# Two feed-forwards: from the fifth pair, products of 512 columns on a normed operand made by GpSimd

**Profile.** The page is one execution under the profiler, slowest core; times in us unless marked ns, Lnnn a source line. Parts: engine busy times, 40 slices in busy tenths (PEclk is TensorE's granted clock), DMA queues, the critical chain, the costliest instruction groups (busy, mean ns, idle before and its releaser), DMA issues.

```text
span 1223.6 us, 25744 instructions
## 1 busy us (share of the span) xinstructions
PE 1187.5 (97%) x9170; PEld 1139.7 (93%) x9170; DVE 975.9 (80%) x1763; ACT 709.9 (58%) x1097; POOL 33.2 (3%) x62
## 2 busy tenths in 40 slices
PE   9999999999999999999999889999999999999997
PEld 7989999999899999999999888998998999999996
DVE  7877998887998888898888698988985657666566
ACT  6576665556445555565555667877765436545453
POOL 0000000000100010000000000000000000000000
PEclk9999999999999999999999999999999999999999
DMA  7634676664665687666655435457545455655550
GB/s 271 190 104 164 203 236 223 216 213 156 239 231 216 243 293 243 220 211 219 222 194 184 155 133 196 144 177 179 171 154 191 155 194 187 204 188 180 184 185 35
DMA packets 72751, 235.69 MB, mean 193 GB/s; under 512 B 7393, under 2 KB 16097, under 8 KB 72561
## 3 DMA queue, kind: packets, MB, share of 16 engines
q1 hardware_dynamic: 64016, 203.86, 50.0%
q0 software_dynamic: 8528, 30.98, 7.4%
q10 hardware_dynamic: 144, 0.02, 0.0%
HBM read 233.73 MB, written 1.09 MB: 192 GB/s over the span
## 4 chain that ended last, share of the span: by engine, by line
PE 85%; DVE 11%; ACT 2%; issue 2%; DMA 0%; DVEq 0%; SPq 0%; ACTq 0%; PEldq 0%
PE ps L194 27%; PE ps L195 26%; PE ps L196 26%; DVE w_lo L186 3%; DVE arena L1828 1%; PE ps L1540 1%; DMA w_raw<-stream 0%; DVE arena L1880 0%; DVE arena L1789 0%; DVE arena L437 0%; DVE b_lo L1795 0%; PE ps L1210 0%; PE ps L1220 0%; PE ps L552 0%; PE ps L1222 0%
## 5 line engine op out<-in xcount | busy, mean ns | idle before, releaser
L194 PE MATMUL ps<-a_hi,w_hi 128*128 128x256 f32 x1656 | 475.8, 287 | 10.5 <-DVE w_lo L186 3.9
L186 DVE TENSOR_TENSOR w_lo<-w_raw,w_hi 128x1024 fp32r<-128x1024 f32 x381 | 460.7, 1218 | 11.0 <-ACT w_hi L181 5.1
L195 PE MATMUL ps<-a_lo,w_hi 128*128 128x256 f32 x1656 | 469.0, 283 | 0.0
L196 PE MATMUL ps<-a_hi,w_lo 128*128 128x256 f32 x1656 | 468.9, 283 | 0.0
L181 ACT ACTIVATE w_hi<-w_raw 128x1024 fp32r<-128x1024 f32 x381 | 390.6, 1048 | 28.2 <-PE ps L196 24.5
L194 PEld LDWEIGHTS ps<-a_hi,w_hi 128*128 128x128 f32 x1656 | 317.9, 192 | 17.7 <-issue 12.7
L195 PEld LDWEIGHTS ps<-a_lo,w_hi 128*128 128x128 f32 x1656 | 318.1, 192 | 0.4
L196 PEld LDWEIGHTS ps<-a_hi,w_lo 128*128 128x128 f32 x1656 | 318.0, 192 | 0.0
L194 PE MATMUL ps<-b_hi,w_hi 128*128 128x256 f32 x672 | 191.2, 284 | 5.5 <-DVE b_lo L906 4.1
L196 PE MATMUL ps<-b_hi,w_lo 128*128 128x256 f32 x672 | 190.1, 283 | 0.0
L195 PE MATMUL ps<-b_lo,w_hi 128*128 128x256 f32 x672 | 190.0, 283 | 0.0
(11 more groups left out here) (278 smaller groups left out, 1434.4 us busy)
## 6 DMA issues: line engine op xcount, KB each, us to landing
w_raw<-stream SPq DMA_DIRECT2D x381, 512.0 KB, 3.7
arena<-ada POOLq DMA_DIRECT2D x48, 512.0 KB, 5.1
c_hi<-cum_rows POOLq DMA_DIRECT2D x4, 1024.0 KB, 8.6
arena<-x SPq DMA_DIRECT2D x2, 512.0 KB, 4.4
con<-consts SPq DMA_DIRECT2D x1, 1024.0 KB, 5.8
arena<-row_cols POOLq DMA_DIRECT2D x2, 512.0 KB, 4.7
out<-arena SPq DMA_DIRECT2D x4, 256.0 KB, 2.2
arena<-c_rows POOLq DMA_DIRECT2D x1, 512.0 KB, 4.0
```

The lines of the kernel that those rows point to most:

```text
L186: dve.tensor_tensor(w_lo[:, s % RING], w_raw[:, s % RING], w_hi[:, s % RING].bitcast(F32), ALU.subtract).then_inc(w_lo_ready, 1)
L194: pe.matmul(o, wh, xh, start=start, stop=False, skip_group_check=shared)
L195: pe.matmul(o, wh, xl, start=False, stop=False, skip_group_check=shared)
L196: return pe.matmul(o, wl, xh, start=False, stop=stop, skip_group_check=shared)
```

**Starting point.**

- time, median of 3 runs (range): 1224.32 us (1223.7 to 1226.62)
- the profiled execution: its own time, its span: 1225.42 us, 1223.6 us
- TensorE matmul busy, share of the span, count: 1187.5 us, 97%, 9170
- VectorE busy: 975.9 us, 80%
- ScalarE busy: 709.9 us, 58%
- GpSimd busy (only issues DMAs): 33.2 us, 3%
- mean DMA rate: 193 GB/s
- chain that ended last: TensorE 85%, VectorE 11%, ScalarE 2%, issue 2%

**Reference program.**

```python
def rms_norm(x, g):
    y = xf * lax.rsqrt(jnp.mean(xf * xf, axis=-1, keepdims=True) + EPS)
    return y * g

def conv_ffn(h, w_up, conv_w, conv_b, w_down):       # h = rms_norm(x, norm_ffn_g)
    u = h @ w_up                                     # 256x1024 @ 1024x5632
    up = jnp.pad(u, ((0, 0), (CONV_W - 1, 0), (0, 0)))
    u = sum(up[:, j:j + seq] * conv_w[j] for j in range(CONV_W)) + conv_b   # 3 taps
    a, b = u[..., :D_FF], u[..., D_FF:]              # D_FF = 2816
    return (jax.nn.silu(a) * b) @ w_down             # 256x2816 @ 2816x1024
```

**Patch.** b_hi and b_lo become the two halves of one tile, b_both, so that high and low part of a tile lie side by side. Once the factor inv is known, GpSimd adds a_hi and a_lo, multiplies by inv (in sq) and subtracts; ScalarE rounds in between. This fills n_hi, n_lo, the upper eight tiles of b_both. From the fifth pair on, w_hi is multiplied with both halves in one matmul of 512 columns (hi*hi in the lower half of the bank, hi*lo in the upper), and w_lo with the high half in one of 256. ScalarE copies the upper half out of PSUM (low_half), and VectorE adds it to the lower half where it multiplied by inv before. The first four pairs stay as they were; the loops start at the fifth pair. The semaphores of the two feed-forwards are merged into one set that counts on.

```diff
...
         w_lo = sb("w_lo", [P, RING, SLAB], F32R)
         a_hi, a_lo = sb("a_hi", [P, NT, SEQ], F32R), sb("a_lo", [P, NT, SEQ], F32R)
-        b_hi, b_lo = sb("b_hi", [P, 2 * NT, SEQ], F32R), sb("b_lo", [P, 2 * NT, SEQ], F32R)
+        b_both = sb("b_both", [P, 2 * NT, 2, SEQ], F32R)
+        b_hi, b_lo = b_both[:, :, 0], b_both[:, :, 1]
+        n_both, n_hi, n_lo = b_both[:, NT:2 * NT], b_hi[:, NT:2 * NT], b_lo[:, NT:2 * NT]
         c_hi_wide, c_lo_wide = sb("c_hi", [P, NT, SEQ + 2], F32R), sb("c_lo", [P, NT, SEQ + 2], F32R)
         c_hi, c_lo = c_hi_wide[:, :, 0:SEQ], c_lo_wide[:, :, 0:SEQ]
         res = sb("res", [P, NT, SEQ])
...
                     if k == NT - 1:
                         mm.then_inc(w_used, 1)
+        def both_slab(pe, s, bank, both, it=None, ds=0, first=True, last=True):
+
+            slab_ready(pe, s, it, ds)
+            for k in range(NT):
+                t = slice(k * P, (k + 1) * P)
+                pe.matmul(ps[:, bank, :].rearrange("p (i t) -> p i t", i=2), w_hi[:, s % RING, t], both[:, k], start=first and k == 0, stop=False)
+                mm = pe.matmul(ps[:, bank, 0:SEQ], w_lo[:, s % RING, t], both[:, k, 0], start=False, stop=last and k == NT - 1)
+            mm.then_inc(w_used, 1)
+
         def down_slab(pe, s, hi, lo, first, last, it=None, ds=0):
             slab_ready(pe, s, it, ds)
...
             pool.wait_ge(o_lo_ready, HEADS_A)
             pool.dma_start(cond_row, c_rows).then_inc(cond_in, 16)
             for i in range(ADA_TILES):
+                if i == 2:
+                    norm_tiles(pool, 0, 1)
+                if i == ADA_TILES - FFN_DOTS + 2:
+                    norm_tiles(pool, 1, 3)
                 if DOT_LAST[i] >= 0:
                     pool.wait_ge(dot_done, DOT_LAST[i] + 1)
                 pool.dma_start(ada_raw[:, DOT_BUF[i]], ada[i]).then_inc(ada_landed[DOT_BUF[i]], 16)
...
         a_out_f = sem("a_out_f")
         eps_ready = sem("eps_ready")
         idle_ready, x_in_2, par_in_2, ones_in, admit_in = (sem(n) for n in ("idle_ready", "x_in_2", "par_in_2", "ones_in", "admit_in"))
-        idle = b_lo[:, 14:16].bitcast(F32)
+        idle = b_both[:, 2 * NT - 1].bitcast(F32)
         key_sq, key_sum = sem("key_sq"), sem("key_sum")
         q_sq, q_sum = sem("q_sq"), sem("q_sum")
         key_diag, key_spread, key_norm, dup_done, dup_ready = (sem(n) for n in ("key_diag", "key_spread", "key_norm", "dup_done", "dup_ready"))
...
         UNROLL = 4
-        LATER = (FF_PAIRS - 4) // UNROLL
+        PLAIN = 4
+        LATER = (FF_PAIRS - PLAIN - 2) // UNROLL
+        assert PLAIN + UNROLL * LATER == FF_PAIRS - 2
         LOOP_DOTS_AT = (0, 2)
         LOOP_DOTS = len(LOOP_DOTS_AT)
         assert LOOP_DOTS * LATER == FFN_DOTS
-        assert (FF_PAIRS - 2) % UNROLL == 0
         top[0] = 0
         up, conv = area(2, 2, SEQ), area(2, 2, SEQ)
         gate, glu = area(2, SEQ), area(2, SEQ)
-        ffn_sems = [{n: sem(f"ffn{i}_{n}") for n in ("up_out", "tap", "conv", "gate", "glu", "hi", "operand")} for i in range(2)]
+        low_up = area(2, 2, SEQ)
+        tile_scaled, tile_whole, tile_hi_ready, tile_normed, low_copied = sem("tile_scaled"), sem("tile_whole"), sem("tile_hi_ready"), sem("tile_normed"), sem("low_copied")
+        f = {n: sem(f"ffn_{n}") for n in ("up_out", "tap", "conv", "gate", "glu", "hi", "operand")}
         def pair_at(s0, p):
...
             return 3 * p + 6 if p < FF_PAIRS - 2 else 2 * FF_PAIRS + p
+        def norm_tiles(pool, L, v):
+
+            def low(k):
+                pool.wait_ge(tile_hi_ready, NT * L + k + 1)
+                pool.tensor_tensor(n_lo[:, k], sq[:, k], n_hi[:, k].bitcast(F32), ALU.subtract).then_inc(tile_normed, 1)
+
+            pool.wait_ge(inv_ready, v)
+            for k in range(NT):
+                pool.tensor_tensor(sq[:, k], a_hi[:, k].bitcast(F32), a_lo[:, k].bitcast(F32), ALU.add).then_inc(tile_whole, 1)
+                pool.wait_ge(tile_whole, NT * L + k + 1)
+                pool.tensor_tensor(sq[:, k], sq[:, k], inv[:, :], ALU.mult).then_inc(tile_scaled, 1)
+            for k in range(NT):
+                low(k)
+
         def ffn_pe(pe, L, s0, v):
             def up_half(p, half, it=None, each=None):
                 if p >= 2:
-                    pe.wait_ge(f["up_out"], val(2 * (p - 2) + half + 1, it, 2 * UNROLL))
-                slab_gemm(pe, pair_at(s0, p) + half, ps[:, 6 - 2 * (p % 2) + half, 0:SEQ], a_hi, a_lo, it, 3 * UNROLL, each=each)
+                    pe.wait_ge(f["up_out"], val(2 * FF_PAIRS * L + 2 * (p - 2) + half + 1, it, 2 * UNROLL))
+                bank = 6 - 2 * (p % 2) + half
+                if p < PLAIN:
+                    slab_gemm(pe, pair_at(s0, p) + half, ps[:, bank, 0:SEQ], a_hi, a_lo, it, 3 * UNROLL, each=each)
+                else:
+                    both_slab(pe, pair_at(s0, p) + half, bank, n_both, it, 3 * UNROLL)
             def up_pair(p, it=None):
...
                     up_half(p, half, it)
             def down(p, it=None):
...
                 down_slab(pe, s0 + down_order(p), b_hi[:, p % 4], b_lo[:, p % 4], p == 0, p == FF_PAIRS - 1, it, 3 * UNROLL)
             if L:
...
             pe.wait_ge(inv_ready, v)
             up_pair(2)
             down(0)
+            up_pair(3)
+            down(1)
+            pe.wait_ge(tile_normed, NT * (L + 1))
             with pe.Fori(0, LATER) as it:
                 for u in range(UNROLL):
-                    up_pair(3 + u, it)
-                    down(1 + u, it)
-            for p in range(3 + UNROLL * LATER, FF_PAIRS):
+                    up_pair(PLAIN + u, it)
+                    down(PLAIN - 2 + u, it)
+            for p in range(PLAIN + UNROLL * LATER, FF_PAIRS):
                 up_pair(p)
                 down(p - 2)
             down(FF_PAIRS - 2)
             down(FF_PAIRS - 1)
         def ffn_act(act, L, s0, v, next_gain):
             def prm(p, j, it):
                 c = COL[f"ffn{L}"] + 8 * p + j
...
             def tap(p, half, it=None):
...
                 if p >= 2:
...
                 act.activation(conv[:, p % 2, half], up[:, p % 2, half], ACT.Identity, bias=prm(p, 6 + half, it),
                                scale=prm(p, 3 * half + 2, it)).then_inc(f["tap"], 1)
+            def low_half(p, half, it=None):
+
+                if p >= PLAIN:
+                    act.wait_ge(w_used, val(pair_at(s0, p) + half + 1, it, 3 * UNROLL))
+                    act.activation(low_up[:, p % 2, half], ps[:, 6 - 2 * (p % 2) + half, SEQ:2 * SEQ], ACT.Copy).then_inc(low_copied, 1)
+
+            def high_tiles(a, b):
+
+                for k in range(a, b):
+                    act.wait_ge(tile_scaled, NT * L + k + 1)
+                    act.activation(n_hi[:, k], sq[:, k], ACT.Copy).then_inc(tile_hi_ready, 1)
+
             def silu(p, it=None):
...
                 act.activation(gate[:, p % 2], conv[:, p % 2, 0], ACT.Silu).then_inc(f["gate"], 1)
             def hi(p, it=None):
...
                 if p >= 2:
                     act.wait_ge(w_used, val(pair_at(s0, p) - 3, it, 3 * UNROLL))
                 act.activation(b_hi[:, p % 4], glu[:, p % 2], ACT.Copy).then_inc(f["hi"], 1)
...
                 if p == 0:
                     norm_root(act, v, EPS_A)
                     act.activation(table_probe[:, 5 + L:6 + L], ident[:, 0:1], ACT.Silu).then_inc(act_step, 1)
+                low_half(p, 0, it)
                 tap(p, 0, it)
                 if p == 0 and L == 0:
                     act.wait_ge(cond_in, 16)
                     act.activation(cond_row, cond_row, ACT.Silu).then_inc(cond_ready, 1)
                 if 2 <= p < FF_PAIRS - 1:
                     hi_ahead(act, s + 6, it, ds)
+                low_half(p, 1, it)
                 tap(p, 1, it)
                 if p == 0:
                     hi_ahead(act, s + 6)
                 silu(p, it)
+                if p in (1, 2):
+                    high_tiles(*((0, 3), (3, NT))[p - 1])
                 hi(p, it)
                 if p == FF_PAIRS - 1:
                     for n in range(5, 9):
                         hi_ahead(act, s + n)
             act.wait_ge(par_in_2, 16)
-            pair(0)
-            pair(1)
+            for p in range(PLAIN):
+                pair(p)
             with act.Fori(0, LATER) as it:
                 for u in range(UNROLL):
-                    pair(2 + u, it)
-            for p in range(2 + UNROLL * LATER, FF_PAIRS):
+                    pair(PLAIN + u, it)
+            for p in range(PLAIN + UNROLL * LATER, FF_PAIRS):
                 pair(p)
             load_root_table(act, v + 1)
             for j in range(NT // 2):
                 act_prep_pair(act, v + 1, j, next_gain)
         def ffn_vec(dve, step, L, s0, v, next_gain):
             def prm(p, j, it):
                 c = COL[f"ffn{L}"] + 8 * p + j
                 return par[:, c:c + 1] if it is None else par[:, bass.ds(it * 8 * UNROLL + c, 1)]
             def evict(p, half, s, it, ds):
```

(50 more changed lines are left out.)

**After the run.** New time over old: 1.0094, so slower.

The changed kernel takes 1237.08 us (median of 4 runs, 1234.25 to 1239.08) against 1225.47 us of the kernel before on the same chips: a ratio of 1.0094, 95% interval 1.0081 to 1.0106. It is slower by 11.6 us. The profiled execution of the changed kernel took 1234.25 us, so its span, 1232.4 us against 1223.6, shows 8.8 us of that.

A forecast was written before the change was run, and what follows sets the result against it. TensorE was taken to bound the feed-forwards; 1224.3 us less 6 for merged products plus 2 for the ends of the two feed-forwards gave 1220.3 us, with 1214.5 to 1229 in 8 of 10 cases.

The forecast's parts named there:

- the 24 GpSimd operations: Entry of each feed-forward: they have two pairs, 17 us, and need 10 at VectorE's 0.42 us each, so they fit.
- way to the other side: GpSimd needs 1 us per operation or holds VectorE up, TensorE waits some 5 us per feed-forward: about 1230 us; slower 0.22.
- TensorE's gain: From the fifth pair on: merging two 256-column products into one of 512 saves 0.0105 us at 576 places, 6 us.
- The loop between ScalarE and VectorE: Eviction waits for ScalarE's copy behind its rounding: about 8.5 us a round against a pair's 8.39; VectorE falls back 0.1 to 0.2.
- The 1 us per feed-forward set aside for the end of the stage: End of each feed-forward: six slabs hide VectorE's falling back until the last operand, which costs 1 us.

**Why the prediction was wrong.**

**It forecast 1220.3 us, 4 us under the 1224.3 us of the kernel before; measured were 1237.08 us, 11.6 us over the 1225.47 us of the kernel before and outside the range of 1214.5 to 1229.** The main cause is GpSimd's tensor work at the entry of each feed-forward, mostly because it slows VectorE, for which TensorE then waits. With that work taken out and every other instruction of the change in place (the operand then holds other numbers), the kernel took 1222.33 us, 3.1 us under the kernel before. With the work in place, but the fifth pair no longer waiting for its last results, it took 1233.08 us: 10.75 us come with GpSimd's running, though no wait of another engine ends with it. The wait for its tiles makes the other 4.0 us. The kernel before, with 24 GpSimd operations added per feed-forward whose results nobody uses, went from 1225.47 to 1238.32 us.

**The step that failed** is the one on the 24 GpSimd operations: it gave them two pairs, 17 us, found that at VectorE's 0.42 us each they need 10, and put their cost at nothing. Two things were wrong in it. They took 26.6 us, 1.03 us each and 1.95 us of waiting, not 10 to 17, so TensorE waited 2.38 us for them in each feed-forward. Above all the sum had no term for what they do to VectorE: its operations with two SBUF inputs took 842 to 918 ns instead of 421 to 483, so in the first 24 us it finished 30 instructions instead of 41, TensorE stood 2.87 us for the first operand and 1.59 for a slab's remainder (0 and 0.62 in the kernel before). The prediction's way to the other side did name 1 us per operation and that GpSimd might "hold VectorE up". It priced them at some 5 us in each feed-forward and 1230 us in all, which lay outside its own range; the two entries cost 8.0 and 3.7 us. In the Trainium skill, the page "GPSIMD Engine Reference", section "8. Key points", says that GpSimd shares its SBUF interfaces with VectorE and that the two contend in instructions of VectorE with two SBUF inputs. This trace agrees: the eviction from PSUM kept its 411 ns.

**The clock was left out.** TensorE stood idle for 2.87 us in the first feed-forward, VectorE being late, and behind that its granted clock fell, to 0.73 on average between 127.6 and 133.9 us (stretch, busy time and instructions of TensorE, its weight loads, VectorE, ScalarE and GpSimd, granted clock, DMA share, GB/s; then the last matmul of the slab behind the wait, which began at 127.79):

```profile
127.60:133.90 6.30, 4.53 (x24) 4.35 (x25) 6.20 (x8) 3.11 (x7) 6.07 (x7) 0.73 0.23 83
132.04 0.28 PE L198 MATMUL ps<-b_both,w_lo 128*128 128x256 f32 x1
```

From the first to the last start of a down slab's 24 matmuls are 2.76 us elsewhere (124.80 to 127.56 in the kernel before), and here 132.04 - 127.79 = 4.25 us: 1.5 us more. They start 0.21 us apart up to 130.9 us and then 0.12. In the second feed-forward there was no such wait and no fall of the clock, and its entry cost 3.7 us instead of 8.0. The Trainium skill's page "TensorE: Matmul & The Clock Gate", section "Part 1: The HAM clock gate (the "warmup" mystery)", says that the array's clock is gated according to how busy it has been; the lower level after the idle time agrees with it. The medians differ by 11.6 us and the profiled spans by 8.8; the slower runs of the changed kernel have lower mean clocks (0.988 at 1239.08 us, 0.994 at 1234.25), so longer stretches at the lower level may be the rest, which no trace of the changed kernel shows. How long the level lasts does differ: in the kernel whose fifth pair did not wait for GpSimd's last results, the same slab behind the same wait of 2.87 us ran at it from end to end, 5.07 us from its first to its last start.

**TensorE's gain was right in kind and too large for this order of matmuls.** The forecast took 0.0105 us per merged product from a stage with only 512-column matmuls (0.227 us apart), 6 us in all. Measured is a pair of 8.53 us instead of 8.64, 1.94 us per feed-forward, 3.9 us in all: 0.353 us for a 512 and a 256 against 0.36 for three of 256. Without the tensor work on GpSimd and with a slab's eight matmuls of 512 columns ahead of its eight of 256, it was 0.349, 6.2 us in all. So the 2.2 us that were missing are the price of taking turns between two widths. That the forecast met the grouped form so closely is in part luck: it took two products of 256 columns as 0.237 us, from a count of 169 matmuls in 20 us that takes in those at its edges, and they start 0.120 us apart, 0.24 for two. By these the merged form would win 0.24 - 0.227 = 0.013 us a place, 7.5 us, and 1.3 us of that stay unexplained.

**The loop between ScalarE and VectorE did not hold TensorE up.** The eviction waits for a copy that ScalarE makes behind its rounding, and the prediction put one round of this, eviction to eviction, at 8.5 us, just above TensorE's pair. While VectorE catches up after the entry, its timeline shows the loop's own pace, 8.26 us, under TensorE's 8.53:

```profile
202.62 0.42 DVE L1122 TENSOR_TENSOR arena<-ps,arena 128x256 f32<-128x256 f32 x1 [1.18 <-ACT arena L1051]
210.88 0.42 DVE L1122 TENSOR_TENSOR arena<-ps,arena 128x256 f32<-128x256 f32 x1
```

The copy took 0.36 us instead of the 0.45 of the prediction, and from eviction to product it was 5.19 us instead of 5.27. TensorE has no gap between 160 and 280 us. The 1 us per feed-forward set aside for the end of the stage was 0.42.

**What to carry to other kernels.**

Work moved to an "idle" GpSimd is not free where VectorE is nearly full: count how many of VectorE's operations in that stretch read two tensors from SBUF, and price them at double while GpSimd computes (here those of 256 columns; those of 1024 took 1.2 to 1.45 times as long). Look for the price where a stage begins: here TensorE had three slabs of other work ahead of the first gated operand in one feed-forward and stood 2.87 us, five in the other and did not stand. Such an idle time can also cost the clock. What would be gained over the whole stage (here 3.9 us in 36 pairs) must be set against that one entry. And where matmuls of two widths are mixed, put those of one width together.

**What the runs showed of the hardware.**

- VectorE with two SBUF inputs, 254 to 256 columns: 421 to 483 ns alone, 842 to 918 ns beside GpSimd's tensor operations; with 1024 columns 1215 ns alone and up to 1.76 us beside them; with one input from PSUM 411 to 416 ns in both.
- GpSimd, two fp32 inputs of 128x256: 0.73 to 0.92 us for an addition or multiplication, and 1.6 to 1.7 us beside a VectorE subtraction of 1024 columns. Both engines lose.
- Matmuls of 512 columns start 0.23 us apart when grouped; in turns with 256 columns a couple takes 0.353 us, grouped 0.349.
- TensorE's granted clock behind an idle time: in all three kernels with GpSimd's tensor work it fell to the lower level behind the wait of 2.87 us, for 24 matmuls in one of them and for part of them in the changed kernel. Behind 2.32 us it fell in one feed-forward (0.52) and not in the other, and behind 2.38 us in neither. At the lower level matmuls of 256 columns start 0.21 us apart instead of 0.12.
